# Split-precision projections of 256 tokens: the high and low parts of the moving operand side by side in one 512-column product, and two mixers' ends reordered

## The diff under test

Where a projection is 256 wide, the high and low parts of the moving operand now lie in one tensor with an index in front, and one matmul moves both: 512 columns, `a_hi x [b_hi | b_lo]`, into both halves of the bank. The third product, `a_lo x b_hi`, moves 256 columns into the first half. Whoever takes the result out adds the two halves: VectorE with a reduction (`join`), or with two accumulating operations in place of one. The feed-forward stages, the dilated attention's q and k, the output projections and the row-wise value projections are done so; the first chunk of a stage, the last tile of an output projection, retention's q, k and gate, the dilated attention's values and the odd mixer's q, k and z stay as they were.

Two ends are reordered. The odd mixer's three z units (short convolution) come after the differential attention's loop rather than ahead of q and k, and its output projection takes the attention's chunks first and the convolution's last. The dilated attention's output projection begins ahead of the last two head pairs' value products, which are put between its chunks. The copies of dilated q and k move from ScalarE to VectorE.

```diff
+    def join(self, out, bank):
+        return Issued(self.eng and self.eng.tensor_reduce(out, bank[:, :].rearrange("p (s c) -> p c s", s=2), AX, ALU.add))
...
+def product_wide(e, bank, a_hi, a_lo, b_both, start, stop):
+    out = bank[:, :].rearrange("p (s c) -> p s c", s=2)
+    if start:
+        e.matmul(out, a_hi, b_both, True, False, loose=True)
+        return e.matmul(out[:, 0, :], a_lo, b_both[:, 0, :], False, stop, loose=True)
+    e.matmul(out[:, 0, :], a_lo, b_both[:, 0, :], False, False, loose=True)
+    return e.matmul(out, a_hi, b_both, False, stop, loose=True)
...
+def last_narrow(i):
+    return i != KC - 1
...
@@ dve_gated @@
+    if n == T and (half == 0 or last_narrow(kk)):
+        for i, part in enumerate(halves(bank)):
+            if i:
+                e.wait_ge(k.vector, ("h_left", stage, half, kk))
+            e.scalar_tensor_tensor(k.hT[:, kk, 0:T], part, k.gate[:, kk, 0:1], k.hT[:, kk, 0:T], ALU.mult, ALU.add).then_inc(
+                k.vector, ("h" if i else "h_left", stage, half, kk))
+        return
...
@@ act_ffn, dve_ffn @@
+        if n == T:
+            e.wait_ge(k.vector, (f, "sum", j, 0, q))
+            e.activation(k.sg[:, q, 0:n], k.sg[:, q, 0:n], ACT.Silu).then_inc(k.scalar, (f, "silu", j, q))
+            return
...
+    def sums(j, base, q, dst):
+        e.wait_ge(k.product, in_name(f, j, base, q))
+        if j:
+            e.wait_ge(k.vector, (f, "gated", j - 2, q))
+        e.join(dst[:, q, 0:n], k.out_of(in_name(f, j, base, q))).then_inc(k.vector, (f, "sum", j, base, q))
...
@@ pe_odd, after the loop of the differential attention @@
+    for c in range(3):
+        u = take(e, ("odd", ODD_Z[c]), w, 0, KC, ODD_Z[c], 256)
+        pe_pair(e, u, x, T, [("odd", ODD_Z[c], j) for j in range(2)],
+                [(k.scalar, ("z", 2 * c + j), False, ODD_V) for j in range(2)])
+        if c == 0:
+            pe_diff_turn(e, t, 10)
+            pe_diff_turn(e, t, 11)
+            for i in range(8, 12):
+                pe_diff_values(e, t, i)
+        else:
+            pe_diff_features(e, t, c - 1)
+        pe_ada_step(e)
     pe_diff_features(e, t, 2)
...
+def pe_att_out(e):
+    k = e.k
+    t = Dilated(k)
+    def last_but_one(e):
+        pe_att_values(e, t, t.PAIRS - 2)
+        for r in range(3):
+            pe_att_turn1(e, t, t.PAIRS - 1, r)
+        pe_att_turn0(e, t, t.PAIRS - 1)
+    taken = lambda i: (k.vector, ("h", "att_out", 1, i), False, ATT_SCORES if i < 4 else None)
+    pe_tiles(e, "att_out", k.io["attn_w_out"], MIX_COLS, t.out, T, taken, lambda e: None,
+             {5: last_but_one, 6: lambda e: pe_att_values(e, t, t.PAIRS - 1)}, wide=last_narrow)
```

More of the change, by code:

```diff
@@ L271, in product3, with halves @@
     return e.matmul(out, a_lo, b_hi, False, stop)
+def product_wide(e, bank, a_hi, a_lo, b_both, start, stop):
[5 more added lines that the diff above has]
+    return e.matmul(out, a_hi, b_both, False, stop, loose=True)
+def halves(bank):
+    return bank[:, 0:256], bank[:, 256:512]
 def wait_operand(e, x, kk):
@@ L276, in wait_operand, with project, project_first @@
     e.wait_ge(e.k.vector, (x.tag, "lo", kk))
-def project(e, u, c, x, n, bank, ks=range(KC), k0=0, start=True, stop=True):
+def project(e, u, c, x, n, bank, ks=range(KC), k0=0, start=True, stop=True, wide=False):
     for kk in ks:
         wait_operand(e, x, kk)
-        last = product3(e, bank[:, 0:n], u.hi[:, kk - k0, c:c + P], u.lo[:, kk - k0, c:c + P], x.hi[:, kk, 0:n],
-                        x.lo[:, kk, 0:n], start and kk == ks[0], stop and kk == ks[-1])
-    return last
-def project_first(e, us, x, n, names, taken, aside={}):
-    banks = [e.bank(names[i], *taken[i]) for i in range(4)]
+        hi, lo, first, final = u.hi[:, kk - k0, c:c + P], u.lo[:, kk - k0, c:c + P], start and kk == ks[0], stop and kk == ks[-1]
+        if wide:
+            last = product_wide(e, bank, hi, lo, x.both[:, :, kk, 0:n], first, final)
+        else:
+            last = product3(e, bank[:, 0:n], hi, lo, x.hi[:, kk, 0:n], x.lo[:, kk, 0:n], first, final)
+    return last
+def project_first(e, us, x, n, names, taken, aside={}, order=range(KC), wide=False):
+    banks, k0, kn = [e.bank(names[i], *taken[i]) for i in range(4)], order[0], order[-1]
     for i in range(4):
         u, c = us[i // 2], (i % 2) * P
-        e.wait_ge(e.k.scalar, (x.tag, "hi", 0))
-        e.matmul(banks[i][:, 0:n], u.hi[:, 0, c:c + P], x.hi[:, 0, 0:n], True, False)
-        e.matmul(banks[i][:, 0:n], u.lo[:, 0, c:c + P], x.hi[:, 0, 0:n], False, False)
+        e.wait_ge(e.k.scalar, (x.tag, "hi", k0))
+        e.matmul(banks[i][:, 0:n], u.hi[:, k0, c:c + P], x.hi[:, k0, 0:n], True, False, loose=wide)
+        e.matmul(banks[i][:, 0:n], u.lo[:, k0, c:c + P], x.hi[:, k0, 0:n], False, False, loose=wide)
     for i in range(4):
         u, c = us[i // 2], (i % 2) * P
-        e.wait_ge(e.k.vector, (x.tag, "lo", 0))
-        e.matmul(banks[i][:, 0:n], u.hi[:, 0, c:c + P], x.lo[:, 0, 0:n], False, False)
-    for kk in range(1, KC):
+        e.wait_ge(e.k.vector, (x.tag, "lo", k0))
+        e.matmul(banks[i][:, 0:n], u.hi[:, k0, c:c + P], x.lo[:, k0, 0:n], False, False, loose=wide)
+    for kk in order[1:]:
         if kk in aside:
@@ L305, in project_first, with project_rows, pe_pair @@
             u, c = us[i // 2], (i % 2) * P
[L306 to L308 removed]
+            hi, lo = u.hi[:, kk, c:c + P], u.lo[:, kk, c:c + P]
+            if wide:
+                last = product_wide(e, banks[i], hi, lo, x.both[:, :, kk, 0:n], False, kk == kn)
+            else:
+                last = product3(e, banks[i][:, 0:n], hi, lo, x.hi[:, kk, 0:n], x.lo[:, kk, 0:n], False, kk == kn)
+            if kk == kn:
                 last.then_inc(e.k.product, names[i])
     us[0].last, us[1].last = names[1], names[3]
[L313 removed]
+def project_rows(e, u, x, tb, bank, wide=True):
     for kk in range(KC):
         wait_operand(e, x, kk)
[L316 to L317 removed]
+        hi, lo = x.hi[:, kk, tb * P:(tb + 1) * P], x.lo[:, kk, tb * P:(tb + 1) * P]
+        if wide:
+            last = product_wide(e, bank, hi, lo, u.both[:, :, kk, 0:256], kk == 0, kk == KC - 1)
+        else:
+            last = product3(e, bank[:, 0:256], hi, lo, u.hi[:, kk, 0:256], u.lo[:, kk, 0:256], kk == 0, kk == KC - 1)
     return last
[L321 removed]
+def pe_pair(e, u, x, n, names, taken, wide=(False, False)):
     for q in range(2):
         bank = e.bank(names[q], *taken[q])
[L325 removed]
+        project(e, u, q * P, x, n, bank, wide=wide[q]).then_inc(e.k.product, names[q])
     u.last = names[1]
+def last_narrow(i):
+    return i != KC - 1
 ADA_STEPS = 2 * MODS * 4
@@ L642, in dve_residual @@
         ins = e.tensor_tensor(k.hT[:, kk, 0:T], k.hT[:, kk, 0:T], bank[:, 0:T], ALU.add)
+    if half == 0 or last_narrow(kk):
+        ins.then_inc(k.vector, ("h_left", stage, half, kk))
+        e.wait_ge(k.vector, ("h_left", stage, half, kk))
+        ins = e.tensor_tensor(k.hT[:, kk, 0:T], k.hT[:, kk, 0:T], bank[:, T:2 * T], ALU.add)
     ins.then_inc(k.vector, ("h", stage, half, kk))
@@ L679, in pe_ffn @@
             taken = [(k.scalar, (f, "silu", j, q)) for q in range(2)] + [(k.vector, (f, "gated", j, q)) for q in range(2)]
+            if n == T:
+                taken = [(k.vector, (f, "sum", j, base, q)) for base in range(2) for q in range(2)]
             if j == 0 and f == "a0":
@@ L683, in pe_ffn @@
                 us = [take(e, (f, "in", j, base), w_in, 0, KC, base * FFN, 256) for base in range(2)]
-                project_first(e, us, x, n, names, taken)
+                project_first(e, us, x, n, names, taken, wide=n == T)
             else:
@@ L699, in pe_ffn @@
                     project(e, u, q * P, hid, n, banks[q], range(part * hk, part * hk + hk), part * hk, part == 0,
-                            part == 1).then_inc(k.product, (names[q], part))
+                            part == 1, n == T and (half == 0 or last_narrow(2 * c + q))).then_inc(k.product, (names[q], part))
                 u.last = (names[1], part)
@@ L756, in gated @@
             e.wait_ge(k.vector, (hid.tag, "lo", j - 2 - j0 + q))
-        e.tensor_tensor(k.tmp[:, q, 0:n], k.out_of(in_name(f, j, 1, q))[:, 0:n], k.sg[:, q, 0:n], ALU.mult).then_inc(
-            k.vector, (f, "gated", j, q))
+        if n == T:
+            sums(j, 1, q, k.tmp)
+            e.wait_ge(k.vector, (f, "sum", j, 1, q))
+            up = k.tmp[:, q, 0:n]
+        else:
+            e.wait_ge(k.product, in_name(f, j, 1, q))
+            up = k.out_of(in_name(f, j, 1, q))[:, 0:n]
+        e.wait_ge(k.scalar, (f, "silu", j, q))
+        e.tensor_tensor(k.tmp[:, q, 0:n], up, k.sg[:, q, 0:n], ALU.mult).then_inc(k.vector, (f, "gated", j, q))
         e.wait_ge(k.scalar, (hid.tag, "hi", j - j0 + q))
@@ L765, in dve_ffn @@
             dve_split(e, (f, "in", j, 0))
+            if n == T:
+                for q in range(2):
+                    sums(j, 0, q, k.sg)
             if j:
@@ L778, in dve_ffn, with pe_tiles @@
             between(e)
```

(132 more changed lines are left out.)

70 lines of the change are left out of this document (29 added, 41 removed).

## The computation

```python
def _swiglu(h, w_in, w_out):
    g, u = jnp.split(h @ w_in, 2, axis=-1)
    return (jax.nn.silu(g) * u) @ w_out
# first_block, per layer: h, hc += 0.5*g1*_swiglu(prenorm); mixer (even: Fourier + gated linear attention,
#   odd: short convolution + differential attention); h (and hc in layer 0) += 0.5*g2*_swiglu(prenorm)
# second_block, per layer: x = LN(a*x + retention(x) or dilated_attention(x)); x = LN(a*x + swiglu_ffn(x))
# D = 1024, 256 tokens, FFN_HIDDEN = D_FF = 2816
```

## Baseline

| what | before |
|---|---|
| time, median of 3 runs (lowest to highest) | 2796.29 us (2795.35 to 2797.27) |
| the profiled execution: its own time / span | 2798.11 us / 2796.1 us |
| granted TensorE clock, mean | 0.987 of full speed |
| TensorE matmul busy | 2708.2 us, 97% |
| weight loads busy (they overlap matmuls) | 2387.7 us, 85% |
| VectorE / ScalarE busy | 1270.6 us, 45% / 1028.0 us, 37% |
| DMA moved | 406.06 MB, mean 145 GB/s |
| the chain that ended last, by engine | PE 89%, DVE 5%, ACT 4%, DMA 1%, issue 1% |

### Profiler output for the unedited kernel

The page is one execution under the profiler, slowest core; times in us unless marked ns, Lnnn a source line. Parts: engine busy times, 40 slices in busy tenths (PEclk is TensorE's granted clock), DMA queues, the critical chain, the costliest instruction groups (busy, mean ns, idle before and its releaser), DMA issues.

```text
span 2796.1 us, 41571 instructions
## 1 busy us (share of the span) xinstructions
PE 2708.2 (97%) x18254; PEld 2387.7 (85%) x18254; DVE 1270.6 (45%) x1627; ACT 1028.0 (37%) x1341; POOL 184.6 (7%) x171
## 2 busy tenths in 40 slices
PE   6999999999999999999999899999999999999998
PEld 4877888877877887878888799999999999988998
DVE  4323334655333334333355555565555544554554
ACT  4222223534222224212243543444644444544443
POOL 0000000111000000000001000010010010233000
PEclk9999999999999999999999999999999999999999
DMA  7443444324444344434243145454445546652452
GB/s 268 157 139 134 138 147 148 122 88 158 143 144 139 128 147 151 154 127 150 66 142 104 32 158 188 160 192 151 161 141 184 163 164 197 174 133 91 149 194 81
DMA packets 398611, 406.06 MB, mean 145 GB/s; under 512 B 7264, under 2 KB 397232, under 8 KB 398432
## 3 DMA queue, kind: packets, MB, share of 16 engines
q1 hardware_dynamic: 398432, 403.40, 43.9%
HBM read 402.25 MB, written 1.12 MB: 144 GB/s over the span
## 4 chain that ended last, share of the span: by engine, by line
PE 89%; DVE 5%; ACT 4%; DMA 1%; issue 1%; POOL 0%; SPq 0%; ACTq 0%; DVEq 0%; POOLq 0%
PE bank L97 88%; DVE w_lo L108 2%; ACT w_hi L104 1%; PE bank L100 1%; DVE tmp L116 1%; ACT x_hi L104 1%; DMA w_raw<-in_even_w_in 0%; DVE x_lo L116 0%; DMA ident<-in_ident 0%; DVE df_sc L125 0%; ACT df_e L105 0%; POOL acc L108 0%; ACT at_pT L104 0%; DVE hT L116 0%; DMA w_raw<-in_ada_w 0%
## 5 line engine op out<-in xcount | busy, mean ns | idle before, releaser
L108 DVE TENSOR_TENSOR w_lo<-w_raw,w_hi 128x2048 fp32r<-128x2048 f32 (+2 forms) x331 | 695.5, 2104 | 897.6 <-ACT w_hi L104 897.0
L97 PE MATMUL bank<-x_hi,w_hi 128*128 128x256 f32 (+1 forms) x3064 | 1006.0, 329 | 13.5 <-DVE w_lo L108 7.3
L97 PE MATMUL bank<-x_hi,w_lo 128*128 128x256 f32 (+1 forms) x3064 | 996.7, 326 | 0.0
L97 PE MATMUL bank<-x_lo,w_hi 128*128 128x256 f32 (+1 forms) x3064 | 992.3, 326 | 0.0
L104 ACT ACTIVATE w_hi<-w_raw 128x2048 fp32r<-128x2048 f32 (+2 forms) x331 | 578.3, 1750 | 465.2 <-PE bank L97 307.1
L97 PEld LDWEIGHTS bank<-x_hi,w_hi 128*128 128x128 f32 x3064 | 584.4, 191 | 74.8 <-issue 25.1
L97 PEld LDWEIGHTS bank<-x_hi,w_lo 128*128 128x128 f32 x3064 | 584.6, 191 | 47.7
L97 PEld LDWEIGHTS bank<-x_lo,w_hi 128*128 128x128 f32 x3064 | 582.8, 191 | 47.4 <-issue 0.7
L97 PE MATMUL bank<-hid_hi,w_hi 128*128 128x512 f32 (+1 forms) x1056 | 356.0, 337 | 1.7 <-ACT ada_rows L104 1.7
L97 PE MATMUL bank<-hid_lo,w_hi 128*128 128x512 f32 (+1 forms) x1056 | 354.9, 336 | 0.0
L97 PE MATMUL bank<-hid_hi,w_lo 128*128 128x512 f32 (+1 forms) x1056 | 354.8, 336 | 0.0
(11 more groups left out here) (253 smaller groups left out, 2239.3 us busy)
## 6 DMA issues: line engine op xcount, KB each, us to landing
w_raw<-in_ffn_w_in SPq DMA_DIRECT2D x88, 1024.0 KB, 6.1
w_raw<-in_ada_w SPq DMA_DIRECT2D x72, 1024.0 KB, 9.4
w_raw<-in_ffn_w_up SPq DMA_DIRECT2D x44, 1024.0 KB, 5.0
w_raw<-in_attn_w_in SPq DMA_DIRECT2D x36, 1024.0 KB, 4.9
w_raw<-in_ffn_w_out SPq DMA_DIRECT2D x32, 768.0 KB, 4.8
w_raw<-in_ret_w_in SPq DMA_DIRECT2D x24, 1024.0 KB, 5.1
w_raw<-in_ffn_w_out SPq DMA_DIRECT2D x32, 640.0 KB, 4.3
w_raw<-in_odd_w_in SPq DMA_DIRECT2D x12, 1024.0 KB, 5.0
```

Source lines behind the costliest of these rows:

```text
L97: return Issued(self.eng and self.eng.matmul(out, lhsT, rhs, start=start, stop=stop, skip_group_check=loose))
L108: return Issued(self.eng and self.eng.tensor_tensor(out, a, b, op))
```

## Forecast, written ahead of the run

The prediction took TensorE to set the time where the change acts: 2796 us, less 33 for fewer matmuls, less 10 for the reordered ends, plus 2 for delays by the joins, about 2755 us, range 2738 to 2778.

## Timing with the edit

Change in run time: +0.87%.

The changed kernel takes 2822.15 us (2818.95 to 2825.03), the kernel before 2796.78 us: a ratio of 1.0087, with a 95% interval of 1.0074 to 1.0100. It became slower by about 25 us, although its TensorE has 2486 matmuls fewer and is busy 10 us less. The profiled execution has a span of 2817.2 us against 2796.1 us.

The account below looks back on a forecast made before the run.

Parts of the forecast that it names:

- it fits: Per pair of 1 MB units (about 11.1 us), VectorE's four joins add 2.4 to 3.4 us to 6.3 us of work.
- The term of 2 us: Time added for joins delaying the low weights a little, and for VectorE already on the path in the odd mixer's loop.
- The rival: Feed-forward stages run by VectorE's joins and splits, some 12 us a pair instead of 11.5, near 2815 us; slower: 0.05.
- The low chance: For the whole kernel, slower was given 0.05, within 0.2% 0.05, and faster by over 0.2% 0.90.
- The matmul gain: About 2486 triples become wide, each falling from 359 to 346 ns: 2486 x 13.2 ns = 33 us gained.
- The reordered ends: Odd mixer's and dilated attention's ends fill idle TensorE, 12 and 6.7 us; some idle stays, so 10 us gained.

## Looking back

### Why the prediction was wrong

**What the forecast was.** 2755 us: 33 us gained by fewer matmuls, 10 us by the reordered ends, 2 us lost to the added work on VectorE. The measured time was 2822 us, slower than the 2797 us before.

**The step that failed: "it fits".** The forecast added up VectorE's operations in a pair of weight units (one of the gate, one of the up projection, 1 MB each): 6.3 us, and 2.4 to 3.4 us for four joins. It found them to fill less than TensorE's 11.1 us, and allowed 2 us for all delays by the joins. The sum was right: VectorE is busy 8.69 us in a pair. What counts is the loop that it forms with ScalarE. In the timelines both engines keep to the order of the program: ScalarE starts the high part of a later weight unit, at 2098.23 us, right behind its second silu, at 2097.91 us. Before, the silus read the bank themselves, beside VectorE's low part; now they wait for VectorE's joins, which stand behind that low part, and VectorE's next low part waits for the high part. So low part, joins, silus and high part follow one another, and a pair takes 13.40 us where TensorE needs 64 matmuls of 175.6 ns, 11.2 us. In the kernel before, the loop had 2.50 us to spare in a pair of 11.52 us, so it was about 9 us long, an estimate; it grew by some 4.4 us, of which the joins' own time, four of 0.68 us, is 2.7; the rest comes from the low part of 2.29 us, which the silus no longer run beside. The term of 2 us measured 50 us: without the joins of the gate and up projections (the second half of the bank left unread) the changed kernel took 2772.20 us instead of 2822.15 us.

**The main cause is this order, and it is shown.** With all joins kept and the high part moved ahead of the silus (and one split earlier in a stage's first pair), the kernel took 2774.22 us instead of 2822.15 us, and a pair 11.02 us instead of 13.40 us. VectorE's busy time in a pair was nearly the same (8.60 and 8.69 us). With the joins kept and the old 256-column matmuls put back in the gate and up projections, it took 2825.68 us; with the wide matmuls kept and no joins there, 2772.20 us. The matmul form was not the cause. The joins in the new order cost 2 us by the medians, less than the 7 us over which either kernel's runs lie.

**Where the loss sits.** In three feed-forward stages of 256 tokens: 191.1, 193.1 and 192.3 us before, 201.6, 204.3 and 204.7 us after. With their gate and up projections alone put back to three 256-column matmuls and no join, the kernel took 2783.46 us. TensorE starts with units split ahead, uses this lead up at 2.2 us a pair, and then stands still at the end of the gate and up projections and in the output projection. The first pair pays too: in the stage after retention TensorE waited 3.0 us there for a low part, where the kernel before waited 1.9 us.

**The rival.** The prediction's strongest way to slower (it gave 0.05 to any slower time) named the stages and almost the time, 2815 us at some 12 us a pair, but by a total of joins and splits on VectorE above the unit's time. That total was never reached, and the run with the high part moved ahead refutes it: VectorE did the same work, and the time fell to 2774.22 us. That the number came near is luck. The low chance came from summing one engine; the chain across two engines, which the timeline of the kernel before already showed with its 2.50 us to spare, was not added up.

**The matmul gain: right in kind, too large.** The forecast took 13.2 ns a triple (the three matmuls of one product, now two) from 512- and 256-column streams apart. Alternating, a wide triple takes two matmuls of 171.55 us / 977 = 175.6 ns, 351 ns (with the high part moved ahead, where TensorE runs unbroken); the old one three of 169.44 us / 1410 = 120.2 ns, 361 ns. The gain is 9.4 ns, by that an estimated 23 us over 2486 triples instead of 33 us. In the gate and up projections, without joins, narrow and wide products differ by 2783.46 - 2772.20 us; over 3 x 348 triples that is about 11 ns, and 9.5 ns by the stages' times in the two profiles.

**The reordered ends: less than forecast, by how much stays open.** The forecast took 10 us from the order alone. In the profile of the changed kernel the odd mixer's section went from 200.4 to 196.1 us and the dilated attention's from 338.5 to 331.6 us, 11.2 us together. Four variants that differ from it in the feed-forward stages alone, and so have the same ends, show 196.0 to 197.7 and 331.4 to 335.8 us, so the gain of both is 6.7 to 11.2 us. In them lie 576 wide triples, 5.4 us at 9.4 ns, which leaves some 1 to 6 us for the order, an estimate. No run took the two apart.

### What to carry to other kernels

When work moves from one engine to another, add up the chain across engines in program order for one turn of the loop, and compare it with the turn of the engine that sets the pace; a busy sum on the receiving engine says too little. Read the spare time from the timeline: it is the wait that the pacing engine ends, here 2.50 us. Where an operation now waits for the other engine, put work that is ready and that the pacing engine needs ahead of it; that change of order was worth 48 us here. Then look at the spare time again: after it the loop took 11.02 us beside TensorE's 11.2 us, so little more work would fit. The Trainium skill (Perfetto Trace Analysis, section "Tensor Engine Instruction (MATMUL, LD_WEIGHTS)") says that ScalarE and VectorE take what is issued to them strictly in order; the trace agrees, with a split of 1.90 us behind two silus, back to back with the next one once it stood ahead of them.

### What the hardware showed unexpectedly

Widths mixed in one stream did not cost quite what each cost alone: behind a 512-column matmul of the new kernel the next starts 233 ns later (the median in the stage after retention), behind a 256-column one 117 ns later, 350 ns together, where the streams of one width have 226 and 120 ns, 346 ns together.

Pauses of TensorE were followed by a lower clock. From 2079 to 2082.5 us, with the wait of 3.0 us in the first pair, TensorE was busy 1.27 us of 3.5; then, from 2082.5 to 2086 us, the granted clock was 0.52, the lower level, 1.2 GHz, for nearly all of it, and the window counts 14 matmuls in 3.5 us, where 175.6 ns each gives 20. The window (busy us and count of TensorE, weight loads, VectorE, ScalarE, GpSimd, then the granted clock, DMA share and GB/s):

```profile
2082.50:2086.00 3.50, 3.50 (x14) 2.94 (x12) 1.98 (x3) 1.90 (x3) 0.00 (x0) 0.52 1.01 348
```

Another such window follows the waits in the output projection (0.52 from 2239.7 to 2243 us). Each of the three stages has one at its first pair and one in its last output projection (0.50 to 0.52); in the kernel before all three ran at 1.00. What this alone added to the kernel's time was not measured.
